# Two gated attentions on Trainium2: joint head states, top score levels copied by ACT, level queries on DVE, scores on row halves of the array

## The chip, the cores and the metric

One Trainium2 chip, all 8 cores. Every core runs the same program; the cores differ only in which tokens of the second block they own. The metric is the device time in microseconds of the slowest core, median of the runs. Engines are named as in the profile: PE (TensorE), DVE (VectorE), ACT (ScalarE), POOL (GpSimd), SP (SyncE).

## The reference, cut to what matters

Two transformer blocks in float32 on 1024 tokens of width 1024. The change touches only the gated linear attention of the first block, which runs twice: as `gla` (4 heads, 64 key features, 128 value features) and as `hgrn` (4 heads, 64 and 64).

```python
def chunk_gated_linear_attn(q, k, v, g):      # CHUNK = 64 steps of a scan
    b_cum = jnp.cumsum(g_c, axis=2)
    diff = b_cum[:, :, :, None, :] - b_cum[:, :, None, :, :]
    decay = jnp.exp(jnp.where(causal, diff, -jnp.inf))
    scores = jnp.einsum('bhtd,bhsd,bhtsd->bhts', q_c, k_c, decay)
    o_c = (jnp.einsum('bhts,bhsv->bhtv', scores, v_c)
           + jnp.einsum('bhtd,bhdv->bhtv', q_c * jnp.exp(b_cum), state))
    state = (jnp.exp(b_last[:, :, 0, :, None]) * state
             + jnp.einsum('bhsd,bhsv->bhdv', k_c * jnp.exp(b_last - b_cum), v_c))
...
o_a = merge_heads(rms_norm(o_a) * gla_norm_w[l]) * jax.nn.silu(ga)
```

The decay sits inside the sum over features, so scores can't be one product of queries and keys.

## The kernel before, in words

The program is a row of stages, each with its own instruction stream per engine and semaphores between them. In order: projection for gla, gated attention gla, projection for hgrn, gated attention hgrn, then the stick attention, the first block's output, and the second block. All of the first block is computed by every core.

`stage_gated_attention` works in chunks of 128 tokens (8 tiles, `NT`) and on a pair of heads at a time: `for g in range(2)` is the first and second pair. The features of two heads lie on the 128 partitions, 64 rows each, tokens on the free axis.

**Levels.** Within a tile of 128 tokens the decay is split by powers of two. At level l (0 to 6) the tokens fall into blocks of 2h, h = 2^l. Keys of a left half decay to its last token, queries of a right half from it. `differences(l)` on DVE (L1250, L1251) writes both log decays into `E`, ACT takes the exponential (L1045), DVE multiplies the left halves by the keys into `C` (`keys`, L1258), POOL the right halves by the queries into `Q` (L1017, one product per head). `Q` has a slot per head, and the other head's rows in it are zero. Then PE multiplies (L1164): per tile one product of 128 rows by 128 moving columns, both heads side by side. `pick(l)` on DVE (L1271) copies from PSUM into `S` what the level's mask allows, four copies of 128x256. E, C, Q and the PSUM banks have two slots each, so level l waits for level l-2. The diagonal is the query-key product of a token with itself (L1024 on POOL, L1176 on PE, L1278 on DVE, which also clears `S`).

**States.** PE adds up the tile's keys and values (L1184). `states()` on DVE (L1294, L1296) runs the recurrence over 7 tiles, head after head on 64 partitions, each step behind the one before. The states of the two heads lie in separate slots of `ST`, with zeros between them cleared once by POOL (L1026).

**Outputs.** When all picks are done, PE makes per tile one product of the decayed queries `qe` with both states (L1198, 256 moving columns) and two of the scores with the values (L1202). ACT squares and copies them (`store_out`, L1060, L1064 or L1068), DVE divides by the root and gates, PE turns the result (`turn_out`, L1137). For the first pair this second half of the work (`divide`, `gate`) stands in DVE's queue among the levels of the second pair. Before the second pair's first scores come `turn_keys` (L1147) and the diagonal.

**Jobs in the gaps.** Between the levels PE runs pieces of a projection (`gap.run_pe`, L252 to L254): in gla the gates of gla, 16 jobs of 24 matmul rows, in hgrn the stick's queries and keys, 12 rows a piece. ACT stores each job (`gap.store_act`, L302). PE's outputs of a pair wait for the last store. In gla, the gates get their silu on ACT (`raw_gates`, L1119) after the last store of a pair.

**Order on ACT at the end of a pair.** The last jobs' stores, then for the first pair `start(1)`, which begins the second pair (L1088, L1091, L1045 twice, with DVE's key product and second differences between them), then silu, then the squares of the outputs.

float32 products are two matmul rows each in the trace (so 8 tiles give 16 rows).

## Time and profile before

| | |
|---|---|
| three runs | 1192.74, 1209.96, 1244.77 us, median 1209.96 |
| the profiled execution | 1194.88 us |
| its span on the slowest core (core 3) | 1193.2 us |
| spans of the 8 cores | 1177.6 to 1193.2 us |
| mean granted clock of the 8 cores | 0.923 to 0.944 of full |
| PE busy | 1034.1 us (87%) |
| DVE busy | 657.5 us (55%) |
| ACT busy | 435.4 us (36%) |
| POOL busy | 194.6 us (16%) |

The span runs from the first to the last instruction of the slowest core; the 1.7 us between it and the time lie around it. A busy share is a mean over stages with different limits, so the part that matters is read stage by stage. gla's attention lies at 154 to 290 us of the span and hgrn's at 385 to 517.

### The profile page before, as it was taken

The page shows a single profiled execution, that of the slowest core. Times are in us where ns is not written, and L with a number is a line of the kernel's source. Part 1 is how long each engine was busy: PE and PEld are TensorE (multiplying, and loading weights), DVE is VectorE, ACT ScalarE, POOL GpSimd, SP SyncE. Part 2 cuts the span into 40 slices and gives each one's busy share as a digit, 9 for nine tenths or more (in the row PEclk, how much of TensorE's full clock was granted, in tenths as well). Part 3 has the DMA queues.
Part 4 walks back from the last instruction along what each step waited for, and adds up shares of the span by engine and source line. Part 5 has one row for each costly group of instructions (what it writes and reads, how often), then busy time and mean ns, then how long its engine had stood idle before and what let it go on. Part 6 is the DMA issues. An engine that isn't in the chain of part 4 may idle for free. (4 is left out here: it accounts for less than half of the span.)

```text
span 1193.2 us, 16655 instructions; the slowest of 8 cores (1177.6 to 1193.2 us)
## 1 busy us (share of the span) xinstructions
PE 1034.1 (87%) x6470; PEld 847.2 (71%) x6470; DVE 657.5 (55%) x1254; ACT 435.4 (36%) x920; POOL 194.6 (16%) x226
## 2 busy tenths in 40 slices
PE   4789987887999788889899899987889858889997
PEld 1577887876898677787367688877557644889963
DVE  1463587784234779750487576546568995323311
ACT  2333331616262214241375233222357735223310
POOL 3000063641000636400021222110000000001100
PEclk9789998897999789889899899997899968999999
DMA  9902000004020000130722111065022208569930
GB/s 257 305 10 71 1 1 1 1 1 143 1 71 1 1 1 1 34 109 9 233 55 56 55 37 37 2 202 188 1 71 71 72 0 286 148 216 287 310 153 18
DMA packets 71660, 104.77 MB, mean 88 GB/s; under 512 B 11682, under 2 KB 38082, under 8 KB 71582
## 3 DMA queue, kind: packets, MB, share of 16 engines
q1 hardware_dynamic: 63998, 102.28, 27.1%
q10 hardware_dynamic: 7520, 1.42, 0.7%
q8 instruction: 51, 0.84, 0.3%
q14 instruction: 27, 0.22, 0.1%
q0 software_dynamic: 64, 0.02, 0.0%
HBM read 103.07 MB, written 0.64 MB: 87 GB/s over the span
## 5 line engine op out<-in xcount | busy, mean ns | idle before, releaser
L252 PE MATMUL banks<-chunk_hi,h_hi_at 128*128 128x256 f32 (+1 forms) x384 | 119.1, 310 | 5.4 <-DVE chunk_lo L351 2.5
L253 PE MATMUL banks<-chunk_lo,h_hi_at 128*128 128x256 f32 (+1 forms) x384 | 116.7, 304 | 0.0
L254 PE MATMUL banks<-chunk_hi,h_lo 128*128 128x256 f32 (+1 forms) x384 | 116.5, 303 | 0.0
L252 PE MATMUL banks<-h_hi_at,chunk_hi 128*128 128x512 f32 x224 | 95.4, 426 | 14.5 <-DVE h_lo L740 7.7
L253 PE MATMUL banks<-h_lo,chunk_hi 128*128 128x512 f32 x224 | 92.0, 411 | 0.0
L254 PE MATMUL banks<-h_hi_at,chunk_lo 128*128 128x512 f32 x224 | 91.5, 409 | 0.0
L2862 PE MATMUL banks<-ffn_inT,weights_at 128*128 128x130 f32 x704 | 80.6, 278 | 4.5 <-PEq L2725 4.5
L2862 PEld LDWEIGHTS banks<-ffn_inT,weights_at 128*128 128x128 f32 x704 | 80.4, 193 | 4.7 <-issue 4.7
L252 PEld LDWEIGHTS banks<-chunk_hi,h_hi_at 128*128 128x128 f32 x384 | 75.0, 195 | 10.3 <-issue 3.0
L253 PEld LDWEIGHTS banks<-chunk_lo,h_hi_at 128*128 128x128 f32 x384 | 75.0, 195 | 2.7 <-issue 0.2
L254 PEld LDWEIGHTS banks<-chunk_hi,h_lo 128*128 128x128 f32 x384 | 74.6, 194 | 2.5
L252 PEld LDWEIGHTS banks<-h_hi_at,chunk_hi 128*128 128x128 f32 x224 | 45.4, 203 | 26.8 <-DVE chunk_lo L351 9.2
L351 DVE TENSOR_TENSOR chunk_lo<-weights_at,chunk_hi 128x512 fp32r<-128x512 f32 (+2 forms) x104 | 55.1, 596 | 14.7 <-ACT chunk_hi L336 14.6
L1591 DVE TENSOR_TENSOR_SCAN sb_left<-sb_left,sb_unread 128x128 f32<-128x128 f32 (+7 forms) x32 | 43.5, 1367 | 31.5 <-POOL sb_unread L1445 24.2
L336 ACT ACTIVATE chunk_hi<-weights_at 128x512 fp32r<-128x512 f32 (+2 forms) x104 | 46.1, 528 | 17.2 <-issue 13.1
L254 PEld LDWEIGHTS banks<-h_hi_at,chunk_lo 128*128 128x128 f32 x224 | 44.9, 200 | 10.2
L252 PE MATMUL banks<-chunk_hi,mixed_hi 128*128 128x512 f32 x128 | 50.8, 397 | 1.3 <-PEq L1429 0.7
L253 PEld LDWEIGHTS banks<-h_lo,chunk_hi 128*128 128x128 f32 x224 | 45.6, 203 | 8.9
L1017 POOL TENSOR_TENSOR hgrn_level_queries<-hgrn_decay,hgrn_qT 64x512 f32<-64x512 f32 x28 | 43.0, 1537 | 47.2 <-PE banks L1164 23.3
L253 PE MATMUL banks<-chunk_lo,mixed_hi 128*128 128x512 f32 x128 | 50.5, 395 | 0.0
L254 PE MATMUL banks<-chunk_hi,mixed_lo 128*128 128x512 f32 x128 | 50.3, 393 | 0.0
L1017 POOL TENSOR_TENSOR gla_level_queries<-gla_decay,gla_qT 64x512 f32<-64x512 f32 x28 | 41.4, 1479 | 38.9 <-ACT gla_decay L1045 20.3
(507 smaller groups left out, 2230.7 us busy)
## 6 DMA issues: line engine op xcount, KB each, us to landing
weights_at<-in_w_in SPq DMA_DIRECT2D x13, 2048.0 KB, 10.4
weights_at<-in_w_up SPq DMA_DIRECT2D x22, 1024.0 KB, 13.9
ada_weights<-in_w_ada SPq DMA_DIRECT2D x4, 2048.0 KB, 22.7
weights_at<-in_w_out SPq DMA_DIRECT2D x4, 2048.0 KB, 18.6
weights_at<-in_w_down SPq DMA_DIRECT2D x4, 2048.0 KB, 19.3
x_tile<-in_x SPq DMA_DIRECT2D x8, 512.0 KB, 16.9
ada_gate_weights<-in_w_ada SPq DMA_DIRECT2D x2, 2048.0 KB, 14.1
x_ring<-in_x SPq DMA_DIRECT2D x8, 512.0 KB, 3.6
```

The lines of the kernel that those rows point to most:

```text
L252: nc.tensor.matmul(out, a_hi, b_hi, start=start, stop=False)
L253: nc.tensor.matmul(out, a_hi, b_lo, start=False, stop=False)
L254: return nc.tensor.matmul(out, a_lo, b_hi, start=False, stop=stop)
L336: self.nc.scalar.activation(hi[:, b, :], self.k.w.view(self.n)[:, b, cols], ACT.Copy).then_inc(self.hi_done, 1)
L351: unit.tensor_tensor(self.lo[:, b, cols], self.k.w.view(self.n)[:, b, cols], hi[:, b, :], ALU.subtract).then_inc(self.lo_done, 1)
L1017: pool.tensor_tensor(Q[rows, s % 2, hh, :].rearrange("p (n h) -> p n h", h=h), halves(E[rows, s % 2, :], h)[:, :, 1, :], halves(m.qT[rows, ...
L1591: nc.vector.tensor_tensor_scan(a[:, ::-1], a[:, ::-1], unread[:, T - w:T][:, ::-1], 1.0, ALU.mult, ALU.max).then_inc(left, 1)
L2862: ins = nc.tensor.matmul(bank(n), w[:, b, c0:c0 + P], k.hnT[:, b, :], start=(b == 0), stop=(b == KB - 1))
```

## The change

- `Q` holds both heads in one slot; DVE makes the level's queries in one product on 128 partitions (`queries(l)`, behind `keys(l)`). POOL keeps the two products for `qe` and the gain of the gates, and no longer clears `Q` and `ST`.
- Scores are two products per tile on 64 rows each (`head_rows(hh)`), 64 moving columns, head 0 into one bank and head 1 into the other. `pick` is two copies of 128x512 instead of four of 128x256.
- `ST` has one slot for both heads, 64 rows each. `states()` is one instruction per tile on 128 partitions, and PE's state product two per tile on row halves.
- Levels 5 and 6 have no `pick`. ACT copies their blocks without a mask (`keep_top`): 4 copies of 32 partitions by 8x32, and 2 of 64 by 8x64.
- On ACT, `start(1)` now stands ahead of the last store of the first pair's jobs.
- Outputs of a head have their own bank; `o_mm` counts once per four tiles, so `store_out` runs in two halves.

```diff
-    ST = p(f"{nm}_state", [P, NT, slot + 1, dv], 192)
+    ST = p(f"{nm}_state", [P, NT, dv], 192)
-    Q = p(f"{nm}_level_queries", [P, 2, 2, T // 2], 96)
+    Q = p(f"{nm}_level_queries", [P, 2, T // 2], 96)
-    PICKS = 1 + 4 * 7
+    PICKS, KEPT = 1 + 2 * 5, 6
...
-            pool.memset(Q[:, :, :, :], 0.0).then_inc(blank, 1)
-                for l in range(7):
-                    pool.wait_ge(expd, s + 1)
-                    for hh in range(2):
-                        pool.tensor_tensor(Q[rows, s % 2, hh, :].rearrange("p (n h) -> p n h", h=h),
-                                           halves(E[rows, s % 2, :], h)[:, :, 1, :], halves(m.qT[rows, g, :], h)[:, :, 1, :],
-                                           ALU.mult).then_inc(level_q, 1)
...
+                    pool.wait_ge(o_mm, 2)
+                pool.tensor_tensor(qe[:, :], m.qT[:, g, :], m.kT[:, g, :], ALU.mult).then_inc(prod, 1)
+                if g:
+                    for h in range(2):
+                        gain_gates(0, h)
+                pool.wait_ge(prod, g + 1)
+                pool.wait_ge(eb, 3 * g + 3)
+                pool.tensor_tensor(qe[:, :], qe[:, :], m.qT[:, g, :], ALU.mult).then_inc(qd, 1)
...
+            def keep_top(g, l):
+                b, s = 1 << l, 8 * g + l + 1
+                act.wait_ge(picked, PICKS * (g + 1))
+                for hh in range(2):
+                    act.wait_ge(score, 2 * (7 * g + l) + hh + 1)
+                    src = bank(base(s) + hh).rearrange("p (i q) -> p i q", i=NT)
+                    for n in range(64 >> l):
+                        ins = nc.scalar.activation(S[2 * b * n:2 * b * n + b, hh, :, 2 * b * n + b:2 * b * n + 2 * b],
+                                                   src[2 * b * n:2 * b * n + b, :, b * n:b * n + b], ACT.Copy)
+                        ins.then_inc(kept, 1)
...
-                gap.store_act(act, g, 7)
+                gap.store_act(act, g, 5)
+                keep_top(g, 5)
+                gap.store_act(act, g, 6)
+                keep_top(g, 6)
                 if g == 0:
                     start(1)
+                gap.store_act(act, g, 7)
...
                     for i in range(NT):
-                        out = bank(base(s) + i // 4).rearrange("p (h i t) -> p h i t", h=2, i=4)[:, :, i % 4, :]
-                        ins = nc.tensor.matmul(out, C[:, l % 2, i * P:(i + 1) * P], Q[:, l % 2, :, i * 64:(i + 1) * 64],
-                                               start=True, stop=True)
+                        for hh in range(2):
+                            rows = head_rows(hh)
+                            ins = nc.tensor.matmul(bank(base(s) + hh)[:, i * 64:(i + 1) * 64], C[rows, l % 2, i * P:(i + 1) * P],
+                                                   Q[rows, l % 2, i * 64:(i + 1) * 64], start=True, stop=True)
...
                 pe.wait_ge(picked, PICKS * (g + 1))
+                pe.wait_ge(kept, KEPT * (g + 1))
...
                     if i:
-                        c = (i % 2) * 256
-                        nc.tensor.matmul(bank(i // 2)[:, c:c + 256], qe[:, i * P:(i + 1) * P], ST[:, i, :, :], start=True, stop=False)
+                        for hh in range(2):
+                            bk, c = out_of(i, hh)
+                            nc.tensor.matmul(bk[:, c:c + dv], qe[head_rows(hh), i * P:(i + 1) * P], ST[head_rows(hh), i, :],
+                                             start=True, stop=False)
...
+                def queries(l):
+                    s, h = 7 * g + l, 1 << l
+                    V.tensor_tensor(Q[:, s % 2, :].rearrange("p (n h) -> p n h", h=h), halves(E[:, s % 2, :], h)[:, :, 1, :],
+                                    halves(m.qT[:, g, :], h)[:, :, 1, :], ALU.mult).then_inc(level_q, 1)
...
-                            if i == 0:
-                                ins = V.tensor_copy(ST[rows, 1, slot * hh, :], u)
-                            else:
-                                ins = V.scalar_tensor_tensor(out=ST[rows, i + 1, slot * hh, :], in0=ST[rows, i, slot * hh, :],
-                                                             scalar=dec[rows, i:i + 1], in1=u, op0=ALU.mult, op1=ALU.add)
+                        if i == 0:
+                            V.tensor_copy(ST[:, 1, :], u).then_inc(rec, 1)
+                        else:
+                            V.scalar_tensor_tensor(out=ST[:, i + 1, :], in0=ST[:, i, :], scalar=dec[:, i:i + 1], in1=u,
+                                                   op0=ALU.mult, op1=ALU.add).then_inc(rec, 1)
...
                 for l in range(1, 7):
                     keys(l)
+                    queries(l)
                     if l <= 4:
                         differences(l + 2)
-                    pick(l - 1)
+                    if l <= 5:
+                        pick(l - 1)
...
-                pick(6)
```

The order on DVE in gla, first pair, from the keys of level 2 to the differences of level 5, before:

```order
L1258 TENSOR_TENSOR gla_level_keys<-gla_decay,gla_kT 128x128x4
L1250 TENSOR_TENSOR gla_decay<-gla_bT 128x32x16
L1251 TENSOR_TENSOR gla_decay<-gla_bT 128x32x16
L1271 COPY_PREDICATED gla_scores<-level_masks,banks 128x128x2 x4
L1294 COPY gla_state<-banks 64x128 x2
L1296 SCALAR_TENSOR_TENSOR gla_state<-gla_state,small,banks 64x128 x12
L1303 MEMSET small 128x1
L1258 TENSOR_TENSOR gla_level_keys<-gla_decay,gla_kT 128x64x8
```

And now (line numbers are those of the changed kernel):

```order
L1246 TENSOR_TENSOR gla_level_keys<-gla_decay,gla_kT 128x128x4
L1251 TENSOR_TENSOR gla_level_queries<-gla_decay,gla_qT 128x512
L1238 TENSOR_TENSOR gla_decay<-gla_bT 128x32x16
L1239 TENSOR_TENSOR gla_decay<-gla_bT 128x32x16
L1263 COPY_PREDICATED gla_scores<-level_masks,banks 128x256x2 x2
L1283 COPY gla_state<-banks 128x128
L1285 SCALAR_TENSOR_TENSOR gla_state<-gla_state,small,banks 128x128 x6
L1287 MEMSET small 128x1
L1246 TENSOR_TENSOR gla_level_keys<-gla_decay,gla_kT 128x64x8
```

The query product came in behind the keys; the picks went from four to two, the state copies from two to one and the state steps from twelve to six.

The order on ACT at the end of gla's first pair (L302 stores a job, L1088 to L1045 are `start(1)`, L1119 is silu), before:

```order
L302 ACTIVATE gla_g<-banks 128x256 [waits gla_gates_gap_product] x4
L1088 ACTIVATE gla_k_decayed<-gla_k_decayed 128x1024 [waits gla_state_diff]
L1091 ACTIVATE small<-gla_bT 128x8 [waits gla_state_done]
L1045 ACTIVATE gla_decay<-gla_decay 128x1024 [waits gla_diff] x2
L1119 ACT_TABLE_LOAD
```

And now (L1062 is `keep_top`, L1069 to L1022 `start(1)`, L1104 silu):

```order
L302 ACTIVATE gla_g<-banks 128x256 [waits gla_gates_gap_product]
L1062 ACTIVATE gla_scores<-banks 64x8x64 [waits gla_score,gla_picked]
L1062 ACTIVATE gla_scores<-banks 64x8x64 [waits gla_score]
L1069 ACTIVATE gla_k_decayed<-gla_k_decayed 128x1024 [waits gla_state_diff]
L1072 ACTIVATE small<-gla_bT 128x8 [waits gla_state_done]
L1022 ACTIVATE gla_decay<-gla_decay 128x1024 [waits gla_diff] x2
L302 ACTIVATE gla_g<-banks 128x256 [waits gla_gates_gap_product]
L1104 ACT_TABLE_LOAD
```

The store of the last job moved behind the whole of `start(1)`, and two waits for the scores of the last level came in ahead of it.

## Rows read from the trace of the kernel before

**Rows 1.** Busy time by stretch: two gated attentions; then clock, DMA share, GB/s.
```profile
core 3: us, PE busy (x) PEld busy (x) DVE busy (x) ACT busy (x) POOL busy (x), PEclk, DMA share, GB/s
...
154.00:290.00 136.00, 108.21 (x845) 104.09 (x846) 104.55 (x155) 55.16 (x134) 65.21 (x39) 0.91 0.06 20
...
385.00:517.00 132.00, 106.49 (x637) 93.59 (x638) 101.90 (x162) 43.31 (x133) 62.63 (x38) 0.86 0.06 17
```

**Rows 2.** Waits of PE, whole span: line, releaser: us in total, times, longest.
```profile
PE banks L1164 <- DVE hgrn_level_keys L1258: 15.9, 4, 5.5
PE banks L1164 <- DVE gla_level_keys L1258: 14.9, 6, 6.1
```

**Rows 3.** Timeline of PE, first pair of gla: start, us, engine, line, [idle before].
```profile
163.44 2.05 PE L1164 MATMUL banks<-gla_level_queries,gla_level_keys 128*128 128x128 f32 x16 [2.66 <-DVE gla_level_keys L1258]
...
188.52 3.78 PE L1164 MATMUL banks<-gla_level_queries,gla_level_keys 128*128 128x128 f32 x16 [6.06 <-DVE gla_level_keys L1258]
...
195.51 1.95 PE L1164 MATMUL banks<-gla_level_queries,gla_level_keys 128*128 128x128 f32 x16
197.22 0.36 PE L252 MATMUL banks<-chunk_hi,h_hi_at 128*128 128x256 f32 x1
...
200.17 1.95 PE L1164 MATMUL banks<-gla_level_queries,gla_level_keys 128*128 128x128 f32 x16
```

**Rows 4.** The same of the first pair of hgrn.
```profile
395.96 3.78 PE L1164 MATMUL banks<-hgrn_level_queries,hgrn_level_keys 128*128 128x128 f32 x16 [5.52 <-DVE hgrn_level_keys L1258]
...
423.56 3.78 PE L1164 MATMUL banks<-hgrn_level_queries,hgrn_level_keys 128*128 128x128 f32 x16 [5.08 <-DVE hgrn_level_keys L1258]
...
430.69 1.95 PE L1164 MATMUL banks<-hgrn_level_queries,hgrn_level_keys 128*128 128x128 f32 x16
...
435.21 1.95 PE L1164 MATMUL banks<-hgrn_level_queries,hgrn_level_keys 128*128 128x128 f32 x16
```

**Rows 5.** Timeline of DVE, first pair of gla.
```profile
174.39 2.50 DVE L1271 COPY_PREDICATED gla_scores<-level_masks,banks 128x256 f32<-128x256 uint32 x4
...
182.75 4.87 DVE L1296 SCALAR_TENSOR_TENSOR gla_state<-gla_state,small,banks 64x128 f32<-64x128 f32 x12
...
187.77 0.69 DVE L1258 TENSOR_TENSOR gla_level_keys<-gla_decay,gla_kT 128x512 f32<-128x512 f32 x1
...
189.89 1.43 DVE L1271 COPY_PREDICATED gla_scores<-level_masks,banks 128x256 f32<-128x256 uint32 x4
191.23 0.69 DVE L1258 TENSOR_TENSOR gla_level_keys<-gla_decay,gla_kT 128x512 f32<-128x512 f32 x1
```

**Rows 6.** Timeline of PE, stick scores on row halves, two key counts.
```profile
576.11 0.70 PE L1508 MATMUL banks<-sb_kT,sb_qT 64*128 64x256 f32 x4
...
592.04 1.13 PE L1508 MATMUL banks<-sb_kT,sb_qT 64*128 64x512 f32 x4
593.10 0.55 PE L1531 MATMUL banks<-ident,sb_left 128*128 128x128 f32 x3
```

**Rows 7.** Timeline of PE, hgrn: diagonal products, state products on column halves.
```profile
454.75 1.95 PE L1176 MATMUL banks<-small,hgrn_q_decayed 128*128 128x2 f32 x16
456.62 1.15 PE L1184 MATMUL banks<-hgrn_v,hgrn_k_tokens 128*64 128x64 f32 x32
```

**Rows 8.** Timeline of PE, gla: hand-over between pairs, last scores.
```profile
210.22 0.68 PE L1202 MATMUL banks<-gla_v,gla_scores 128*128 128x128 f32 x4 [0.57 <-ACT gla_g L302]
...
222.29 1.06 PE L1147 MATMUL banks<-ident,gla_k_decayed 128*128 128x128 f32 x8 [3.46 <-ACT gla_out L1064]
223.19 2.65 PE L1176 MATMUL banks<-small,gla_q_decayed 128*128 128x2 f32 x16
...
267.69 1.95 PE L1164 MATMUL banks<-gla_level_queries,gla_level_keys 128*128 128x128 f32 x16
```

**Rows 9.** Timeline of ACT, gla: second pair's start, silu at the end.
```profile
209.97 1.05 ACT L1088 ACTIVATE gla_k_decayed<-gla_k_decayed 128x1024 f32<-128x1024 f32 x1
...
214.82 1.06 ACT L1045 ACTIVATE gla_decay<-gla_decay 128x1024 f32<-128x1024 f32 x1 [2.75 <-DVE gla_decay L1251]
...
268.29 1.28 ACT L1119 ACT_TABLE_LOAD   x1
```

More of the change, by code:

```diff
@@ L939, in stick_queries_and_keys, with head_rows @@
     return GapProjection(nc, k, "stick_qk", jobs, [3, 0, 1, 0, 1, 0, 1, 0], KB // 2, [k.split_qc.settled(), k.split_kc], plan)
+def head_rows(hh):
+    return slice(64 * hh, 64 * hh + 64)
 def stage_gated_attention(nc, k, m, first_block, gap_work, next_chunk, late_split=None, raw_gates=False):
@@ L980, in out_of @@
     def out_of(i, hh):
-        c = (i % 2) * 256 + hh * P
-        return bank(i // 2), c, c + (hh * dv if dv < P else 0)
+        return bank(2 * (i // 4) + hh), (i % 4) * dv
     gap = gap_work(nc, k)
@@ L1263, in pick @@
                     s = 8 * g + l + 1
-                    mask = halves(k.levels[:, l, :], h)[:, :, 1, :].bitcast(U32).unsqueeze(1).to_broadcast([P, 4, 64 // h, h])
+                    mask = halves(k.levels[:, l, :], h)[:, :, 1, :].bitcast(U32).unsqueeze(1).to_broadcast([P, NT, 64 // h, h])
                     dve.wait_ge(picked, picks(s - 1))
-                    for half in range(2):
-                        dve.wait_ge(score, 2 * (7 * g + l) + half + 1)
-                        src = bank(base(s) + half).rearrange("p (hh i b h) -> p hh i b h", hh=2, i=4, h=h)
-                        for hh in range(2):
-                            dst = S[:, hh, 4 * half:4 * half + 4, :].rearrange("p i (b two h) -> p i b two h", two=2, h=h)
-                            V.copy_predicated(dst[:, :, :, 1, :], mask, src[:, hh, :, :, :]).then_inc(picked, 1)
+                    for hh in range(2):
+                        dve.wait_ge(score, 2 * (7 * g + l) + hh + 1)
+                        src = bank(base(s) + hh).rearrange("p (i b h) -> p i b h", i=NT, h=h)
+                        dst = S[:, hh, :, :].rearrange("p i (b two h) -> p i b two h", two=2, h=h)
+                        V.copy_predicated(dst[:, :, :, 1, :], mask, src).then_inc(picked, 1)
                 def diagonal():
@@ L1316, in _ @@
                 keys(0)
+                queries(0)
                 differences(2)
@@ L1374, in _ @@
             run_stores_range(nc, proj, dve, "dve", 4, len(jobs))
-def head_rows(hh):
-    return slice(64 * hh, 64 * hh + 64)
 def stage_stick_attention(nc, k):
```

100 lines of the change are left out of this document (28 added, 72 removed).

## The prediction

> **What bounds the kernel now.** I read the table by stretch first, to see how much there is to win. The two gated attentions, the only stages the diff touches, take 136 us (gla) and 132 us (hgrn) of the 1193.2 us span; PE is busy in 108.21 and 106.49 of them, its granted clock is 0.91 and 0.86, and POOL runs for 65.21 and 62.63 beside DVE's 104.55 and 101.90 [rows 1]. So some 28 and 26 us of idle PE, and matmuls at the lower clock, are what a better order could give back. The waits of PE come next: 14.9 + 15.9 = 30.8 us, in 10 waits, end with DVE's level keys (L1258) [rows 2]. Then PE's timeline. Where it does not wait, a level's scores (197.22 - 195.51 = 1.71 us) and one job (2.95) follow each other every 200.17 - 195.51 = 4.66 us in gla and every 435.21 - 430.69 = 4.52 us in hgrn. After waits of 6.06 and 5.08 us the next step takes 195.51 - 188.52 = 6.99 and 430.69 - 423.56 = 7.13 us: its 16 matmul rows run in 3.78 us and not 1.95, at the lower of the two clock levels, which costs 2.3 and 2.6 us [rows 3, 4]. The DVE timeline shows why PE waits: four picks take 2.50 us while POOL works and 1.43 when it does not, and the state recurrence, one head after the other, holds DVE for 4.87 us just ahead of the keys that PE wants [rows 5]. PE is the limit only between those waits.
>
> **The sum, part by part.** *DVE's step.* Added is a query product of 128x512 per level, priced as the keys' 0.69, which is 0.65 from start to start. Four picks of 256 columns (1.43) become two of 512: between 1.1 (two fixed parts fewer) and 1.4 (twice the keys' 0.69); I take 1.3. A DVE step was 191.23 - 187.77 = 3.46 us where nothing disturbed it [rows 5] and becomes 3.46 + 0.65 - 0.1 = 4.0, under PE's 4.66 and 4.52. The recurrence's 12 instructions in 4.87 us are 0.81 a pair; one instruction with its wait is taken as 0.45 (between 0.41, half a pair, and 0.81), so 6 and a copy take 3.1 and 2.4 us go (bounds 0 and 2.4). The picks of levels 5 and 6 (2.9 us) leave DVE. Keys and queries of the fourth level are then ready about when PE's third job ends. POOL's level queries and clearings go, and with them most of their interference.
>
> *Waits of PE.* Of the 30.8 us, 2.66 and 5.52 stand at the stages' starts [rows 3, 4]. The other 22.6 should go but for about 2, since the norm of the first pair still stands in DVE's queue during the second. Each of the four pairs has one long wait with a stretch at the lower clock behind it: 2 x (2.3 + 2.6) = 9.8. So 22.6 - 2 + 9.8 = +30.4 (bounds 15, if half of the waits stay, and 32.4).
>
> *Scores on row halves.* 16 rows per level become 32, each 64 array rows by 64 moving columns. The nearest rows are the stick scores, also a pair of row halves: four matmuls take 0.70 us at 256 columns and 1.13 at 512 [rows 6]. The slope, 0.43 us per 1024 columns, is half of what a full array takes (1.71 / 16 = 0.107 per 128 columns, so 0.86): two halves run side by side. From start to the next group it is 593.10 - 592.04 = 1.06, so 0.2 us per burst is fixed. The weights stay 128 columns wide, so I do not let the 64 moving columns halve it: 32 x 0.107 / 2 = 1.7, and 0.15 of the fixed part, 1.85 against 1.71. Bounds: 1.15 us, as 32 column-half matmuls of 64 columns take [rows 7], and 3.4, if 32 loads of 128 columns stand in line at 0.107. I take 1.85 as nearest to the row halves themselves. 24 bursts on the path x 0.15 = -3.6.
>
> The trace has a row that speaks against any gain from short matmuls: 16 diagonal products with 2 moving columns take the same 1.95 us as 16 with 128 [rows 7, 3]. By this row the weight load sets the pace. The Trainium skill, TensorE: Matmul & The Clock Gate, section LDWEIGHTS (loading the stationary operand), says that a load costs by its columns and not by its rows; so taken, and with no two loads at once, a burst would cost 3.4 us, which is the first rival.
>
> *Output products.* Per tile the 256-column state product (2 x 256 columns, 0.43) becomes two row halves: 0.21 of streaming and perhaps the fixed 0.2 again. Gain 0 to 1.5 per block of 8 tiles. 0.6 taken, in the two first pairs only, +1.2; in the second pairs ACT's squares end last.
>
> *Stage starts.* In gla, POOL's product of q and k now meets the second differences and not the keys, and a query product is added: 0. In hgrn less of DVE's work runs beside POOL: +2. Together between -1.3 (two query products) and +8.2 (both waits gone).
>
> *The hand-over between pairs.* `gap.store_act(7)` now stands behind `start(1)` on ACT, and PE's output products wait for that store. ACT has, after the last scores: two copies of keep_top (no row; 0.6 each, between 0.36, a pick of 256 columns [rows 5], and 1.05, an exponential of 1024 [rows 9]), then the chain of start, which DVE's products interrupt. That chain took 214.82 + 1.06 - 209.97 = 5.9 us beside POOL [rows 9]; about 4.6 without. Then the store, 0.4. Together 6.2, while PE's last job covers 2.95 and 2.8. So new waits of 3.3 and 3.4 stand where 0.57 [rows 8] and about as much stood: -5.5 (bounds -9, with the chain at 5.9, and -3). In return the second pair's keys are ready early. In gla the 3.46 us wait for ACT's output copies goes and the low clock behind it (the diagonal's 16 took 2.65 and not 1.95 [rows 8, 7]), priced as the stretches above: 3.46 + 2.4 = +5.9. In hgrn there is no such wait: 0 to 1.5, 0.5 taken. Of PE's waits in the rows, those of 3.46, 5.08 and 6.06 have the lower level behind them; 0.57 has not. The new ones are near the shortest of these, so I count one low stretch, -2.5 (0 and -5 are the ends).
>
> *The gla tail.* silu began, with its table load at 268.29, on the last job's store, 1.2 us before the last scores ended at about 267.69 + 1.75 = 269.4 [rows 8, 9]. Now it stands behind keep_top(6), 1.2 us after them, and silu, the turned stores and the squares follow on ACT to the stage's end: -2.4. In hgrn there is no silu: 0.
>
> Sum: 30.4 - 3.6 + 1.2 + 2 - 5.5 + 5.9 + 0.5 - 2.5 - 2.4 = 26. From the profiled execution, 1194.88 us (span 1193.2, 1.7 around it): 1169. The median of the three runs shown, 1209.96, is 1.3% above that execution, the lowest, 1192.74, just under it; the forecast is for runs like the profiled one.
>
> **Rivals.**
> 1. *Row halves do not overlap (slower).* At 3.4 instead of 1.85 us per burst, 1.55 x 28 = 43: 1169 + 43 = 1212. It decides from 1.85 + 26 / 28 = 2.8 us per burst on. For: in the stick rows a slow load could hide behind 256 moving columns, and here it can't; the diagonal row. Against: the slope of [rows 6]. Slower by over 2% needs 3.65 per burst.
> 2. *Changing between the whole array and row halves costs more.* There are 28 bursts of scores and 28 state products inside the outputs. At 0.2 more per burst (-5), 0.2 per state product (-5.6) and no gain in the outputs (-1.2): 26 - 12 = 14, 1181. For: the fixed 0.2 us of [rows 6]. Against: it may be one late load at a group's start. The Trainium skill, TensorEngine Tiling (Array Packing), section Key Properties, states that changing the tiling mode drains TensorE; by that rule the outputs, which alternate 14 times a pair, would not gain at all.
> 3. *DVE stays the bound.* If its step costs 5.0, PE waits 0.4 x 20 = 8 more, and for the norm 2 more: 1179. For: DVE ended all ten waits [rows 2]. Against: the undisturbed step [rows 5].
> 4. *Bursts follow the lower bound*, 1.15 us: PE's steps fall to DVE's 4.0 to 4.1, and 18 of them gain 0.6: 1158.
> 5. *ACT's new order costs more*: both new waits have a low stretch behind them (-2.5) and each is 2 longer (-4): 1175.5.
>
> **How the numbers follow.** Forecast 0.44 (1162 to 1176 its own range, a quarter of it above 1171), rival 4 0.22, rival 2 0.12, rival 3 0.07, rival 5 0.07, rival 1 0.08, half of which is over 2% slower. 2% of 1194.88 is 24 us, about what a measurement of this kernel can tell from no change: faster means under 1171. That is 0.33 + 0.22 + 0.01 each of rivals 2, 3 and 5 = 0.58. Slower by over 2% is 0.04, and the rest, 0.38, within it. The range runs from 1149 (rival 4, no low stretch, the start waits half gone) to 1193; it leaves out rival 1 and a little at the low end.
>
> **What would show it.** Right: PE's waits for DVE keys fall from 30.8 to under 10; the steps are 4.8 us apart; no 3.78 us score burst within the levels; about 3.3 us of wait before each first pair's outputs, ended by ACT's store; silu's table load in gla's second pair 1.2 us after the last scores. Wrong: a burst above 2.5 us (rival 1); outputs no shorter than before (rival 2); PE waiting for DVE at every level (rival 3); steps near 4.1 (rival 4).

## The result, and the profile after

Over ten runs each on one chip the changed kernel took 1223.12 us in the median (1203.32 to 1292.87) and the kernel before 1222.95 (1190.18 to 1297.11). In some executions the cores of one die show a lower granted clock, and the ratio of the others is 1.0109, 95% interval 1.0079 to 1.0139: about 13 us slower, clear of no change though under 2%, where the prediction had 26 us faster. The rows below are of core 3, the core that the rows of before come from, unless another is named.

The table by stretch of the changed kernel, core 3, the two attentions (stretches cut at the stage's first difference and its last copy of turned outputs):

```profile
core 3: us, PE busy (x) PEld busy (x) DVE busy (x) ACT busy (x) POOL busy (x), PEclk, DMA share, GB/s
151.80:290.10 138.30, 123.44 (x1096) 113.74 (x1096) 82.96 (x116) 59.23 (x142) 19.21 (x8) 0.85 0.05 16
388.90:526.00 137.10, 121.07 (x888) 101.97 (x888) 81.73 (x123) 46.63 (x133) 14.87 (x8) 0.78 0.05 16
```

They took 138.3 and 137.1 us. Cut at the same events, core 3 took 132.2 and 129.2 before. DVE and POOL have much less to do than in [rows 1] (DVE 83 and 82 us instead of 105 and 102), yet PE is busy for 15 us more in each, at granted clocks of 0.85 and 0.78 instead of 0.91 and 0.86.

The waits of PE in the same two stretches (line, releaser: us in total, times, longest):

```profile
PE banks L1152 <- DVE gla_level_queries L1251: 4.2, 1, 4.2
PE banks L1191 <- ACT gla_g L302: 3.0, 1, 3.0
PE banks L1152 <- DVE gla_level_keys L1246: 1.5, 2, 0.9
...
PE banks L1132 <- DVE hgrn_k_decayed L1295: 3.4, 1, 3.4
PE banks L1191 <- ACT sb_qT L302: 3.4, 1, 3.4
PE banks L1152 <- DVE hgrn_level_queries L1251: 2.7, 1, 2.7
...
PE banks L1152 <- DVE hgrn_level_keys L1246: 0.7, 1, 0.7
```

Of the 30.8 us for level keys in [rows 2], 2.2 are left (1.5 + 0.7). The waits for the first queries of a stage (4.2, 2.7) stand where 2.66 and 5.52 stood [rows 3, 4], with 3.4 ahead of the turned keys in hgrn instead of 1.20. New are 3.0 and 3.4 ahead of the outputs, as forecast. What was not forecast stands behind them. PE, gla (start, us, engine, line, [idle before]):

```profile
202.07 2.00 PE L1152 MATMUL banks<-gla_level_queries,gla_level_keys 64*128 64x64 f32 x32
...
210.15 0.99 PE L1191 MATMUL banks<-gla_v,gla_scores 128*128 128x128 f32 x4 [3.01 <-ACT gla_g L302]
...
224.24 3.68 PE L1152 MATMUL banks<-gla_level_queries,gla_level_keys 64*128 64x64 f32 x32
...
229.61 3.41 PE L1162 MATMUL banks<-small,gla_q_decayed 128*128 128x2 f32 x16
```

and the same place in hgrn:

```profile
446.69 1.08 PE L1191 MATMUL banks<-hgrn_v,hgrn_scores 128*128 128x64 f32 x4 [3.35 <-ACT sb_qT L302]
...
459.37 3.68 PE L1152 MATMUL banks<-hgrn_level_queries,hgrn_level_keys 64*128 64x64 f32 x32
...
464.74 3.41 PE L1162 MATMUL banks<-small,hgrn_q_decayed 128*128 128x2 f32 x16
```

The eight tiles of outputs, from their first product to the next burst of scores, take 224.24 - 210.15 = 14.09 us and 459.37 - 446.69 = 12.68 us; before they took 6.66 in both. The next scores take 3.61 (224.24 to 227.85) instead of the 1.93 that a burst of 32 rows takes elsewhere, and the diagonal 3.34 instead of 1.87 [rows 7]. The granted clock says why (changed kernel, table by stretch: length, PE busy, then PEclk):

```profile
166.50:173.20 6.70, 6.70 (x50) 0.53 0.01 2
202.00:207.00 5.00, 5.00 (x58) 1.00 0.00 0
210.20:236.50 26.30, 26.30 (x148) 0.50 0.01 2
446.70:472.00 25.30, 23.36 (x148) 0.50 0.00 1
```

PE is busy nearly without a break over the last two stretches, 26 and 25 us long, and its clock stays at the lower level (0.50, 1.2 GHz) to their end. Before, the outputs behind the wait of 0.57 [rows 8] took 6.66 us, at full clock.

Not every core shows it. PE in the same profile, core 2, gla, and the table by stretch of its outputs:

```profile
211.59 0.68 PE L1191 MATMUL banks<-gla_v,gla_scores 128*128 128x128 f32 x4 [3.01 <-ACT gla_g L302]
...
219.64 2.00 PE L1152 MATMUL banks<-gla_level_queries,gla_level_keys 64*128 64x64 f32 x32
211.60:219.60 8.00, 8.00 (x60) 6.23 (x60) 1.01 (x2) 6.20 (x20) 0.00 (x0) 1.00 0.01 2
```

The wait is the same 3.01 us, but the clock stays at 1.00 and the outputs take 8.05 us. On the other seven cores they take 12.9 to 14.1; in hgrn they take 11.3 to 12.7 on all eight. What set this core apart was not separated.

**The stages cut into parts.** For every kernel I take the median over the eight cores of four parts of a stage: *start* (first difference to the second burst of scores), *levels* (on to the first output product, with the wait ahead of it), *hand-over* (on to the second pair's second burst) and *rest* (on to the last copy of turned outputs). The rest of the program is the same in all kernels. It took 916 to 968 us, by core and run, a wider spread than any edit here makes, so the stages are the sharper measure. Each row is one profiled execution; the three kernels that were profiled twice differ in the sum of both stages by 0.4 to 2.5 us, so differences of that size say nothing. As a check on whole programs I take, of every run, the median core span of the die where it is shorter, and the median of that over the runs (below: the shorter die).

| us, gla / hgrn | start | levels | hand-over | rest | sum of both |
|---|---|---|---|---|---|
| before | 20.8 / 20.6 | 35.9 / 37.6 | 25.8 / 21.9 | 51.4 / 47.3 | 261.3 |
| changed | 24.6 / 24.2 | 33.3 / 33.6 | 31.4 / 33.2 | 47.1 / 46.0 | 273.4 |
| e1_store_first | 24.7 / 24.1 | 30.9 / 31.1 | 24.6 / 29.2 | 48.0 / 44.9 | 257.5 |
| f1_store_first_late_product | 21.0 / 22.2 | 30.8 / 30.9 | 24.5 / 30.7 | 47.9 / 45.6 | 253.6 |
| f3_full_outputs | 24.6 / 24.2 | 36.9 / 37.8 | 25.8 / 24.3 | 50.9 / 44.9 | 269.4 |
| g3_full_outputs_store_late | 24.6 / 24.2 | 39.5 / 40.4 | 20.9 / 26.2 | 53.4 / 47.4 | 276.6 |
| h2_grouped_only | 24.6 / 24.0 | 33.3 / 33.8 | 20.0 / 29.4 | 48.0 / 42.0 | 255.1 |
| g2_grouped_states | 21.0 / 21.5 | 31.2 / 31.5 | 25.6 / 22.8 | 46.9 / 42.2 | 242.7 |

The difference of 12.1 between the first two rows is about the 13 us of the result: starts +7.4, levels -6.6, hand-overs +16.9, rest -5.6.

### The profile page after: what moved, and what is told of

Its sections match the earlier page's. It is cut to its first block and busy times, and to the rows that moved or that the text cites. A ratio compares the mean times of both kernels' runs of the same rounds, so it can differ in the third digit from the quotient of the medians.

```text
span 1227.3 us, 17474 instructions; the slowest of 8 cores (1185.7 to 1227.3 us)
## 1 busy us (share of the span) xinstructions
PE 1086.8 (89%) x6974; PEld 888.0 (72%) x6974; DVE 618.9 (50%) x1182; ACT 445.9 (36%) x936; POOL 101.0 (8%) x166
## 5 line engine op out<-in xcount | busy, mean ns | idle before, releaser
L2844 PE MATMUL banks<-ffn_inT,weights_at 128*128 128x130 f32 x704 | 94.6, 308 | 4.5 <-PEq L2707 4.5
L2844 PEld LDWEIGHTS banks<-ffn_inT,weights_at 128*128 128x128 f32 x704 | 94.4, 223 | 4.7 <-issue 4.7
L252 PEld LDWEIGHTS banks<-h_hi_at,chunk_hi 128*128 128x128 f32 x224 | 44.5, 199 | 29.7 <-DVE chunk_lo L351 12.1
L1573 DVE TENSOR_TENSOR_SCAN sb_left<-sb_left,sb_unread 128x128 f32<-128x128 f32 (+7 forms) x32 | 43.5, 1366 | 31.4 <-POOL sb_unread L1427 24.2
L2853 DVE SCALAR_TENSOR_TENSOR ffn_conv<-banks,conv_cols,ffn_conv 128x128 f32<-128x128 f32 x44 | 15.4, 350 | 63.8 <-ACT ffn_conv L2826 63.8
L2826 ACT ACTIVATE ffn_conv<-banks,conv_cols 128x128 f32<-128x128 f32 x44 | 20.1, 458 | 73.2 <-PE banks L2844 73.2
## 6 DMA issues: line engine op xcount, KB each, us to landing
weights_at<-in_w_in SPq DMA_DIRECT2D x13, 2048.0 KB, 10.5
```

Of the source, the lines that this page charges most:

```text
L252: nc.tensor.matmul(out, a_hi, b_hi, start=start, stop=False)
L1573: nc.vector.tensor_tensor_scan(a[:, ::-1], a[:, ::-1], unread[:, T - w:T][:, ::-1], 1.0, ALU.mult, ALU.max).then_inc(left, 1)
L2826: nc.scalar.activation(Y[:, 2 * (f % 2) + v, :], bank(n)[:, HALO:OWN], ACT.Identity, bias=cb[:, c:c + 1], scale=cw[:, 2, c:c + 1]).then_in ...
L2844: ins = nc.tensor.matmul(bank(n), w[:, b, c0:c0 + P], k.hnT[:, b, :], start=(b == 0), stop=(b == KB - 1))
L2853: nc.vector.scalar_tensor_tensor(out=y, in0=bank(n)[:, 1:OWN - 1], scalar=cw[:, 1, c:c + 1], in1=y, op0=ALU.mult, op1=ALU.add).then_inc(y1, 1)
```

## The experiments

Times are medians in us; each group ran on one chip beside the kernel before. Where no ratio is given, the medians alone decide nothing and I go by the stages.

### One piece at a time

**e1_store_first** and **e2_store_late** move only ScalarE's last store of gap work.

```diff
 # e1, on the changed kernel (e2: the opposite move on the kernel before)
                 keep_top(g, 6)
+                gap.store_act(act, g, 7)
                 if g == 0:
                     start(1)
-                gap.store_act(act, g, 7)
```

> The changed kernel with the last store of the first pair's jobs put back ahead of start(1), nothing else. Theory W (the new wait of 3.0 and 3.4 us before the first pairs' outputs drops the clock, and the row-half work behind it, outputs and scores, keeps it low for some 25 us): both waits shrink under 1 us, output products of the first pairs take 8 us and not 13 to 14, the next scores 1.93 and not 3.6, and the time falls by 18 to 26 us against the changed kernel, to 0.985 to 0.995 of the kernel before. Rival H (row halves by themselves lower the clock, whatever stands before them): waits shrink, outputs stay at 12 us or more, the gain is under 8 us, ratio 1.003 or more.

> The kernel before with start(1) put ahead of the last store, nothing else: whole-array outputs behind a long wait (about 5 to 6 us, as start meets POOL's products). Theory W says any wait of this length drops the clock; whether the low stretch is as long with whole-array float32 products decides how much of it is due to row halves. If the persistence is due to row halves, the clock is back within 8 us, outputs take under 11 us, and the time is 8 to 12 us above the kernel before (ratio 1.007 to 1.010). If any of this small float32 work keeps it low, outputs take 13 us, the scores behind them 3.4, and the time is 18 to 30 us above (1.015 to 1.025).

Measured: 1236.07 and 1256.0, beside 1234.83 of before. e1 takes 16 us out of the stages (table; 18 to 26 were expected), levels -2.5 by the waits of 3.0 and 3.35 that shrink to 0.6 and 0.8, hand-overs -6.8 and -4.0. In gla the outputs now take 8.05 at full clock; in hgrn they still take 9.2 and the burst behind them 3.61. e2 lengthens the stages by 16. In gla it did not test what it should: there the wait, 8.2 us, fell ahead of PE's last job, the job stood between it and the outputs, and these took 6.7. In hgrn it did. PE of e2, core 3, hgrn, with the table by stretch:

```profile
456.02 1.19 PE L1202 MATMUL banks<-hgrn_v,hgrn_scores 128*128 128x128 f32 x4 [6.25 <-ACT sb_qT L302]
...
465.54 1.95 PE L1164 MATMUL banks<-hgrn_level_queries,hgrn_level_keys 128*128 128x128 f32 x16
456.00:461.30 5.30, 5.28 (x19) 4.76 (x20) 1.12 (x2) 1.27 (x10) 0.00 (x0) 0.50 0.00 0
461.90:465.50 3.60, 3.60 (x27) 3.39 (x26) 0.00 (x0) 2.54 (x20) 0.00 (x0) 1.00 0.00 0
```

Behind a wait twice as long as the changed kernel's, the whole-array outputs take 9.52 us (8.3 to 9.5 over the cores) instead of 6.67, and the clock is back at 1.00 before they end, as expected of a low stretch that only row-half work prolongs.

**e3_row_scores** and **e4_row_outputs** put one half of the change each on the kernel before.

```diff
 # e3: scores as in the change, but POOL keeps the level queries, one product for both heads
+                        pool.tensor_tensor(Q[:, s % 2, :]..., halves(E[:, s % 2, :], h)[:, :, 1, :],
+                                           halves(m.qT[:, g, :], h)[:, :, 1, :], ALU.mult).then_inc(level_q, 1)
 # e4: joint recurrence, state products on row halves, a bank per head; scores untouched
+                            nc.tensor.matmul(bk[:, c:c + dv], qe[head_rows(hh), i * P:(i + 1) * P], ST[head_rows(hh), i, :],
+                                             start=True, stop=False)
```

> The kernel before with the scores on row halves (32 rows of 64 columns per level, one bank per head), one POOL query product on 128 partitions and picks of 128x512, all seven levels picked by DVE; states, outputs and ACT's order as before. Theory M (changing between whole array and row halves costs a fixed time): a burst takes 1.93 and the job behind it 3.07 in gla, 0.33 more per step; 24 steps cost 8 us, partly inside the waits for DVE, and POOL's single product (about 1.3 us less per level) gives some back: ratio 0.998 to 1.006. Rival: the bursts also keep the clock low after the long waits, so that the step after a wait for DVE costs more than the 2.3 to 2.6 us of the kernel before; then the ratio is over 1.008.

> The kernel before with joint states (one recurrence instruction per tile), state products on row halves, a bank per head and store_out in halves; scores, queries, picks and ACT's order of stores as before. Theory M: at full clock a tile of outputs takes 1.06 and not 0.88, so 8.0 us per block and not 6.7, on the path in the two first pairs (+2.6); the recurrence is 2.27 and not 4.87 us, which shortens four long waits by 2.5 each (-8 to -10) and with them perhaps the low stretches: ratio 0.990 to 0.997. Rival H (row halves lower the clock by themselves): outputs of 12 us or more, ratio over 1.0.

Measured: 1236.73 and 1224.16 beside 1234.83. e3's stages sum to about 263 and e4's to 265 against 261 of before: neither half alone gains. e4's outputs take 8.0 (gla) and 9.1 (hgrn) instead of 6.7, without any late store.

### The start, and whole-array versions

In the changed kernel's gla, DVE's timeline (start, us, engine, line):

```profile
155.79 0.69 DVE L1238 TENSOR_TENSOR gla_decay<-gla_bT 128x512 f32<-128x512 f32 x1
156.39 2.87 DVE L1239 TENSOR_TENSOR gla_decay<-gla_bT 128x512 f32<-128x512 f32 x1
...
176.07 2.46 DVE L1263 COPY_PREDICATED gla_scores<-level_masks,banks 128x512 f32<-128x512 uint32 x2
...
183.49 2.27 DVE L1285 SCALAR_TENSOR_TENSOR gla_state<-gla_state,small,banks 128x128 f32<-128x128 f32 x6
...
188.21 1.31 DVE L1263 COPY_PREDICATED gla_scores<-level_masks,banks 128x512 f32<-128x512 uint32 x2
```

and POOL's timeline of the same time:

```profile
155.88 2.84 POOL L1008 TENSOR_TENSOR gla_q_decayed<-gla_qT,gla_kT 128x1024 f32<-128x1024 f32 x1 [144.71 <-issue]
```

The second half of the difference takes 2.87 us instead of 0.69: POOL's product, begun at 155.88, ends at 158.72, and the difference 0.54 us later, at 159.26. The Trainium skill, SBUF — State Buffer, section Who interferes with whom, says that a DVE instruction with two SBUF inputs contends with a GpSimd one that reads SBUF; the trace agrees with it here (the half begun at 155.79, just ahead of POOL's product, kept its 0.69). PE then waits 4.20 for the queries and runs the diagonal and most of the state products behind at a granted clock of 0.53 (the first stretch above). **f1_store_first_late_product** is e1 with

```diff
             for g in range(2):
                 if g:
                     pool.wait_ge(o_mm, 2)
+                else:
+                    pool.wait_ge(diff, 4)
                 pool.tensor_tensor(qe[:, :], m.qT[:, g, :], m.kT[:, g, :], ALU.mult).then_inc(prod, 1)
```

> e1_store_first, with POOL's first product of queries and keys held back until DVE has both second differences, so that it meets DVE's clearing of C. Stage length is read per core from DVE's first difference to its last copy of turned outputs: before 134.0 (gla) and 127.5 us (hgrn), e1 128.4 and 129.3. Theory P (that product stalled one DVE difference by 2.2 us at each stage's start, hence waits of 4.2 and 3.4 + 2.7 us for the first scores): the difference takes 0.69 again, the waits fall by 1.5 to 2.2, and the diagonal and state products behind them may come at the full clock: gla -2 to -5, hgrn -2 to -3. Rival: the collision only moves to the keys and queries, and both stages stay within 1 us of e1.

Measured: 1211.32 beside 1223.98; repeated as g4_store_first_late_product_again, 1211.38 beside 1210.7, ratio 0.9944 (0.988 to 1.0007). The starts fall by 3.7 and 1.9 (in g4 by 3.7 and 1.2). **f2_full_scores**, **f3_full_outputs** and **f4_no_row_halves** are e1 with the scores, the states and outputs, or both on the whole array again.

> e1_store_first with the scores back on the whole array: a slot of Q per head with zeros between, both written by DVE in two products of 64 rows, picks of 128x256 and the top levels copied by halves of tiles; outputs still on row halves. Theory S (row-half scores cost 0.33 us per step and keep a low clock low): bursts 1.71, jobs 2.95; the score bursts behind the first pairs' outputs take 1.8 and not 2.7 to 3.6; against this a DVE step grows by 0.65 to 4.65, level with PE: gla -2 to -5, hgrn -2 to -5 against e1 (128.4 and 129.3). Rival D (DVE is then the bound): waits for DVE's keys or queries above 4 us per stage, and the stages no shorter than e1.

> e1_store_first with the states and outputs of the kernel before: a slot of ST per head with zeros between, the recurrence head by head (4.87 and not 2.27 us), the state product on the whole array with 256 moving columns; scores still on row halves. Theory O (row-half state products between whole-array ones cost 0.2 per tile and lower the clock without a wait before them): outputs 6.67 at once, the hgrn scores behind them 1.93 and not 3.61, second pair's outputs of gla 6.7 to 8.6 and not 10.7; against this the recurrence is 2.6 longer four times, of which perhaps half shows as a wait at the fourth level: gla -1 to -4, hgrn -3 to -6 against e1. Rival H (row-half scores, not outputs, lower the clock): the scores behind the outputs stay at 2.7 to 3.6 us.

> f2 and f3 together: of the change only DVE's queries, the top levels on ACT, and no interference of POOL are left; nothing on row halves. If S and O add up: the stages take 120 to 125 and 120 to 125 us, ratio to the kernel before 0.985 to 0.992, with no burst of scores over 2 us but the first. If DVE is the bound (step 4.65 and a recurrence of 4.87), waits for level keys come back at the fourth level, 3 us or more four times, with low stretches behind them: 126 to 130 each.

Measured: 1232.84, 1226.57 (ratio 1.0022, 0.9947 to 1.0097) and 1242.08 beside 1223.98; stage sums 264, 270 and 268 against e1's 257.5. So both row-half forms pay, though not on PE: in f3 the outputs take 6.8 us in both stages, but the recurrence head by head brings the key waits back (2.6 to 3.9 us in gla, 3.3 to 4.0 in hgrn, by core, and on most cores a slow burst behind them) and the levels take 36.9 and 37.8 instead of 31. In f2 DVE makes two query products and four picks per level, and the levels take 33.2 and 33.8. f4, expected at 120 to 125 us a stage, took 136.8 and 131.1: without the row halves the rest of the change loses.

### What keeps the clock low

**g1_late_product_only** is the changed kernel with f1's edit alone. **g2_grouped_states** is f1 with the output products of four tiles in two groups:

```diff
+                for q in range(2):
+                    for i in range(4 * q, 4 * q + 4):
+                        for hh in range(2):
+                            if i:                     # row halves, one behind the other
+                                bk, c = out_of(i, hh)
+                                nc.tensor.matmul(bk[:, c:c + dv], qe[head_rows(hh), i * P:(i + 1) * P], ST[head_rows(hh), i, :],
+                                                 start=(i == (4 if q else 1)), stop=False)
+                    for i in range(4 * q, 4 * q + 4):
+                        for hh in range(2):           # whole array
+                            bk, c = out_of(i, hh)
+                            lo = (2 * g + hh) * dv
+                            ins = nc.tensor.matmul(bk[:, c:c + dv], S[:, hh, i, :], m.v[:, i, lo:lo + dv], start=False, stop=(i % 4 == 3))
+                    ins.then_inc(o_mm, 1)
```

**g3_full_outputs_store_late** is f3 with the late store of the changed kernel.

> The changed kernel, with one edit: GpSimd starts its first product of queries and keys of a stage behind VectorE's fourth difference instead of at once. Stages now: 136.4 us (gla) and 137.0 (hgrn); before the change 134.0 and 127.5. Theory P (the early product stalls VectorE's first differences, and TensorE then waits at the start of the stage and runs its first bursts at the lower clock): with ScalarE's store moved back, this edit took the gla stage from 128.4 to about 125 and left hgrn at 129.3, so here gla 133 and hgrn 137, the whole 3 us under the changed kernel and still about 1.008 of the one before. Theory O alone (the late hand-over is the whole loss): no change, 136.4 and 137.0, ratio 1.011.

> The changed kernel with ScalarE's store ahead of its copies for the next block and the late product (as in f1_store_first_late_product), and with the products of one PSUM half written in two groups: the state products on row halves of tiles 1 to 3 (4 to 7) one behind the other, then the eight products with the scores on the whole array. A block then changes between the two forms 4 times instead of 14. At full clock the outputs of a block took 8.05 us with the changes (6.67 on the whole array without them). Theory D (each change of form costs time, about 0.09 us each by 1.06 against 0.88 us a tile): about 7.1 us, and the hgrn outputs, in whose second half the clock falls without a wait, stay at full clock; the stages about 123 and 125. Theory A (row halves overlap only where nothing of the whole array stands between): under 6.2 us. Theory N (the row-half products are slow by themselves): 8.0 us, no change.

> f3_full_outputs (head-by-head states and outputs on the whole array, scores on row halves; stages 138.5 and 131.3) with ScalarE's last store moved behind its copies for the next block again, so that TensorE waits 3.0 and 3.3 us right ahead of the outputs, as in the changed kernel. Theory W (a wait of some 3 us there lowers the clock whatever work is behind it): the outputs take over 10.5 us instead of 6.77, the bursts behind them 3.61 instead of 1.93, and each stage is 8 us longer, as the changed kernel against e1_store_first. Theory R (row-half work is what keeps the clock low): the outputs stay near 7 us and each stage is longer by the wait alone, about 3 us.

Measured beside 1210.7: g1 1208.1 (0.9904, 0.9859 to 0.995), g2 1192.36 (0.9794, 0.971 to 0.9878), g3 1223.93 (1.005, 0.9965 to 1.0135). g1's stages sum to 265, 8 under the changed kernel but 4 over before, and its ratio is better than that by more than 1%. By the shorter die, before took 1186.5 in this group, g1 1188.9, g2 1168.0, g3 1197.8 and g4 1191.3: g1's gain over before is not there, and g4, 9 us under before by its stages, stands 5 over it, so whole programs don't resolve such a difference and g1's ratio is no sign of a gain. PE's timeline in f1's kernel (the run g4), core 3, hgrn, where no wait is over 0.8 us:

```profile
428.34 0.44 PE L1188 MATMUL banks<-hgrn_state,hgrn_q_decayed 64*128 64x64 f32 x4
...
429.29 0.44 PE L1188 MATMUL banks<-hgrn_state,hgrn_q_decayed 64*128 64x64 f32 x4
...
432.62 0.69 PE L1188 MATMUL banks<-hgrn_state,hgrn_q_decayed 64*128 64x64 f32 x4
...
434.29 0.69 PE L1188 MATMUL banks<-hgrn_state,hgrn_q_decayed 64*128 64x64 f32 x4
```

A tile costs 0.95 us at first (428.34 to 429.29) and 1.67 later (432.62 to 434.29): the clock falls in the middle of PE's own work, on all eight cores of f1 and of g4 (outputs 9.8 to 10.3 us, the burst behind 3.61). And PE's timeline in g2, core 3, outputs of gla and of hgrn and what follows:

```profile
204.13 0.94 PE L1189 MATMUL banks<-gla_state,gla_q_decayed 64*128 64x128 f32 x12 [0.56 <-ACT gla_g L302]
205.00 2.05 PE L1195 MATMUL banks<-gla_v,gla_scores 128*128 128x128 f32 x16
206.98 1.16 PE L1189 MATMUL banks<-gla_state,gla_q_decayed 64*128 64x128 f32 x16
208.07 2.05 PE L1195 MATMUL banks<-gla_v,gla_scores 128*128 128x128 f32 x16
210.05 2.00 PE L1154 MATMUL banks<-gla_level_queries,gla_level_keys 64*128 64x64 f32 x32
...
427.34 0.89 PE L1189 MATMUL banks<-hgrn_state,hgrn_q_decayed 64*128 64x64 f32 x12 [0.78 <-ACT sb_qT L302]
...
433.05 2.00 PE L1154 MATMUL banks<-hgrn_level_queries,hgrn_level_keys 64*128 64x64 f32 x32
```

and g2's table by stretch of the two blocks of outputs (PEclk is third from the end):

```profile
204.10:210.00 5.90, 5.87 (x60) 5.47 (x60) 4.93 (x7) 4.42 (x6) 0.00 (x0) 1.00 0.01 3
427.30:433.00 5.70, 5.66 (x60) 5.47 (x60) 4.79 (x7) 4.25 (x19) 0.00 (x0) 1.00 0.00 0
```

The outputs take 5.92 and 5.71 us, under the whole array's 6.66, and the clock stays at 1.00. Of the sixteen hgrn blocks of g2 and h3 fifteen are like this; on core 4 of g2 the clock fell in mid-block without a wait over 0.78 us, and the outputs took 8.3. The sizes of the products fit one account. Sixteen row-half products (an fp32 product counts as two rows here) take 1.09 us, twelve 0.87 (205.00 - 204.13), so 0.055 each and 0.2 once; sixteen on the whole array take 1.98, 0.107 each and 0.2 or somewhat more. Alternating, a tile in gla is 4 x 0.054 + 0.2 and 4 x 0.107 + 0.2 = 1.05, measured 1.06. So each change between the two forms costs 0.2 us, not the 0.09 of my expectation. The Trainium skill, TensorEngine Tiling (Array Packing), section Key Properties, says that a switch of mode drains TensorE. The trace agrees in that a change costs time; whether it is the drain or a late load that takes it, no run here separates.

In g3 the waits of 3.01 and 3.35 us are there, but with whole-array work behind them (core 2, hgrn, two stretches of one block, PEclk behind the busy times):

```profile
454.60:459.80 5.20, 5.19 (x18) 4.73 (x19) 0.83 (x2) 1.26 (x10) 0.00 (x0) 0.50 0.01 3
460.70:464.20 3.50, 3.50 (x25) 3.19 (x23) 0.00 (x0) 2.52 (x20) 0.00 (x0) 1.00 0.00 0
```

The clock returns within 6 us and the burst behind takes 1.93. Over the cores the outputs take 6.8 to 9.6 us in gla and 9.4 to 9.6 in hgrn, between the two theories (about 7 and over 10.5); the stages are 138.9 and 138.2 against 138.6 and 131.3 of f3. In the changed kernel the clock behind the same waits stayed low for 25 us and more.

### Repeats, and the grouping alone

**h1_changed_again** repeats the changed kernel, **h3_grouped_first_late_again** repeats g2, and **h2_grouped_only** is the changed kernel with g2's loop and nothing else: late store and early product stay.

> The changed kernel once more, beside the others on one chip. By its stages (136.4 and 137.0 us against 134.0 and 127.5 before) it should be some 12 us slower than the kernel before, ratio 1.010; g1, with stages 132.6 and 132.5 in its profile, had the ratio 0.990. If the loss is the change's own: stages again about 136 and 137 and a ratio over 1.005. If it was the chip: a ratio under 1.00.

> The changed kernel with one edit: the state products of a PSUM half stand one behind the other, and the products with the scores behind them, so that a block changes between row halves and whole array 4 times instead of 14. ScalarE's late store, and so TensorE's waits of 3.0 and 3.3 us ahead of the outputs, stay, and so does GpSimd's early product. Theory R (the alternation keeps the clock low, the wait alone doesn't): the outputs take 7 to 9 us instead of 12.7 to 14.1, the burst behind them 1.93 instead of 3.61, the stages come to about 128 (gla) and 126 (hgrn), and the kernel is 0.985 to 0.99 of the one before. Theory W (the wait alone keeps it low for some 25 us): outputs over 10 us, the burst behind them 3.61, stages about 134 and 133, ratio about 1.00.

> The kernel of g2_grouped_states once more. Its stages were 124.8 and 118.0 us, 19 us under those of the kernel before; its ratio was 0.979. Again 0.975 to 0.985.

Measured beside 1240.85: h1 1243.98, h2 1214.35, h3 1245.8 (its fastest run, 1194.63, beside 1212.72 of before). Stages: h1 139.8 and 136.1 (136.4 and 137.0 in the first profile); h3 124.7 and 118.5, as in g2. By the shorter die, before took 1195.0, h1 1212.4, h2 1192.8 and h3 1180.8: the loss of the changed kernel and the gain of the grouped one repeat, which h3's median does not show. PE's timeline in h2, core 0, gla and hgrn:

```profile
208.69 1.24 PE L1187 MATMUL banks<-gla_state,gla_q_decayed 64*128 64x128 f32 x12 [3.01 <-ACT gla_g L302]
...
213.14 1.16 PE L1187 MATMUL banks<-gla_state,gla_q_decayed 64*128 64x128 f32 x16
...
216.21 2.00 PE L1152 MATMUL banks<-gla_level_queries,gla_level_keys 64*128 64x64 f32 x32
...
432.58 0.89 PE L1187 MATMUL banks<-hgrn_state,hgrn_q_decayed 64*128 64x64 f32 x12 [3.35 <-ACT sb_qT L302]
...
441.56 3.68 PE L1152 MATMUL banks<-hgrn_level_queries,hgrn_level_keys 64*128 64x64 f32 x32
```

and its table by stretch (length, then busy times, PEclk third from the end):

```profile
208.70:212.00 3.30, 3.30 (x22) 3.08 (x23) 1.01 (x2) 3.06 (x2) 0.00 (x0) 0.57 0.03 5
213.20:221.00 7.80, 7.80 (x91) 7.47 (x92) 0.05 (x1) 7.74 (x39) 4.64 (x3) 1.00 0.00 1
432.60:436.00 3.40, 3.40 (x28) 3.27 (x28) 0.79 (x2) 0.00 (x0) 0.00 (x0) 0.78 0.00 0
436.00:450.00 14.00, 14.00 (x89) 13.59 (x88) 0.00 (x0) 8.01 (x46) 4.81 (x3) 0.50 0.00 1
```

Neither theory holds for both stages. In gla the 3.01 us wait is followed by about 4 us at the lower clock, then by full clock: outputs 7.5 instead of 13.2 (medians; three of the eight cores take 5.9, with no low stretch), as theory R has it. In hgrn the same reorder leaves the clock at 0.50 for 14 us and more from within the block on, outputs 9.1 and on all cores a burst of 3.61, nearer to theory W. With the wait gone as well (g2, h3) hgrn too stays at full clock, but for the one core named above. So in hgrn the wait or the alternation is enough for a long low stretch, in gla it takes both, and even then it comes on seven of eight cores (in h1 and g1 too). In sum h2 takes 18 us from the stages by an order of instructions alone.

## Why the prediction was wrong

By the cut of the table (forecast from its terms, then measured): starts -2, +7.4; hand-overs -5.1 (-1.2 for outputs, -6.4 for the waits that go, +2.5 for a low stretch), +16.9; levels and rest together -18.9 (-30.4, +3.6, +5.5 and +2.4), -12.2. Sum -26, +12.1.

- **The hand-over failed, 22 of the 38 us.** The waits themselves were right: 3.0 and 3.35 for 3.3 and 3.4, ScalarE's chain 4.5 (205.13 to 209.64) for 4.6, the two copies of `keep_top(6)` 1.07 for 1.2. The step that failed is "I count one low stretch, -2.5 (0 and -5 are the ends)". Both had one, and each is 25 us long or more instead of a burst or two. In gla, core 3 against core 2 of the same profile, it cost 14.09 - 8.05 on the outputs, 3.61 - 1.93 on the scores, 1.76 - 0.93, 3.34 - 1.78 and 3.61 - 1.90 on what follows: 11.8 us. I had priced it by stretches of before, where whole-array products or a job stood behind the wait. e1 (hand-overs -10.8) and h2 (-15.2) show both causes by taking one away. What in hgrn lets either cause do it alone stays open.
- **The outputs.** "0.6 taken" for each block was wrong in sign: at full clock 8.05 instead of 6.66 (e1), a loss of 1.4 for a gain of 0.6. Rival 2 had this term: it put 0.2 us on every state product and said that they would not gain; each change costs just that, and g2, with 4 changes for 14, gains the 0.7 and 0.9 that I had looked for. I gave it 0.12.
- **The starts, 9 us off.** I gave the early product of POOL a zero in gla. It meets a difference, as I wrote, and makes 0.69 into 2.87, and the low clock behind PE's longer wait doubles scores and diagonal. f1 shows the product's share (-3.7 and -1.9); the rest of hgrn's start stays.
- **Waits within the levels: right.** 22.6 us became 2.2, and e1's levels, 5.0 and 6.5 shorter than before, have no long burst. DVE's pieces: queries 0.68 for 0.69, picks 1.31 for 1.3, joint recurrence 2.27 + 0.32 for 3.1. f3 shows what the joint recurrence is worth: without it the levels are 6.0 and 6.7 us longer than in e1.
- **Row-half scores: right in kind.** 1.93 against 1.85 per burst, far from rival 1's 3.4: the fixed 0.2 of [rows 6] counts in full, 32 x 0.054 + 0.2. The job behind also took 3.07 instead of 2.95 in gla. A step grew by 0.34 in gla (5.00 for 4.66) and 0.36 in hgrn (4.88 for 4.52) where I had 0.15, so over 24 steps some 5 of the 6.7 us by which levels and rest fell short.
- **[rows 5] were misread.** I put the 2.50 us of four picks down to POOL's work. With POOL idle the two picks of levels 0 and 1 still take 2.46 and 2.45 and those of higher levels 1.31: it goes with the level's narrow blocks. The sum did not rest on it.
- **The gla tail: right.** silu's table load stands 1.2 us behind the last scores.

## What to carry to other kernels

Price a wait by what stands behind it on TensorE, not only by its length: behind the same 3.0 us in gla, whole-array outputs took 8.4 us for 6.8 in the median and the burst after them ran at full clock (g3), while alternating ones took 13.2 for 8.05 and on seven of eight cores what followed for another 12 us ran at half the clock. Keep row-half products together, since each change of form costs 0.2 us; the grouped version with the store first and the product late is the fastest of this study, 0.9794 (0.971 to 0.9878) of the kernel before. When an engine is relieved of work, look at where its remaining instruction now starts: POOL's one product, moved to the stage's start, cost 3.7 us in one stage and 1.9 in the other.

## What the runs showed that I had not expected

- The clock can fall without a wait over 0.8 us: in the hgrn outputs of g4, in PE's unbroken alternation of 64-row and 128-row products; with the same products grouped it stays at 1.00 on 15 of 16 cores. What in the alternation decides this was not separated.
- hgrn's products with the scores move 64 columns and gla's 128; sixteen of them take 1.93 and 1.98 us. So the moving columns did not set their time.
- The masked copy of 128x512 takes 1.23 us each at levels 0 and 1 (2.46 for two) and 0.66 at level 2 and above.
